# The second pass's tokens turned by transposing transfers instead of by TensorE

## The edit

Pass 1 is no longer turned by TensorE and copied out of PSUM by VectorE. `turn(1)` on SyncE waits until the fold has been computed and for `hb` of pass 1, and issues four transposing transfers into `xT[1]`; it stands behind the wait for the first half of `w_in` and ahead of the loads of the memory rows, of `mem_norm_w`, of the x tiles of pass 2 and of `post_norm_w`. `turned(1)` on VectorE scales `xT[1]` in place and stands behind the gates of pass 0; the first block of pass 1 (`xp0`) waits for it, one of the eight scalings at a time. The counts of the semaphores move by one pass.

```diff
     order = [("params",), ("T", 0), ("first",), ("foldT",)] + blocks("q", 2, 0) + [("fold",)]
-    order += [("t", 1, pr) for pr in range(4)]
     order += blocks("xp", 3, 0) + blocks("xc", 3, 0) + blocks("cg", 3, 0)
...
-                    if name == "xp0" and c == 1 and kb % 2 == 0:
-                        read_out(("t", c, kb // 2))
-                    if name == "xp0" and c > 1:
-                        e.wait_ge(s_xts, KB * (c - 2) + kb + 1)
+                    if name == "xp0" and c > 0:
+                        e.wait_ge(s_xts, KB * (c - 1) + kb + 1)
...
             fold_rows()
             fold_out()
-            for pr in range(4):
-                transposed(1, pr)
             pool_chain(0, 0)
...
             for j in range(3):
                 conv_gate(0, j)
+            turned(1)
             pool_chain(0, 2)
...
             def turn(c):
-                filled(("in", "bg2", c - 2))
+                if c == 1:
+                    for kb in range(KB):
+                        filled(("fold", kb))
+                else:
+                    filled(("in", "bg2", c - 2))
                 for i in range(4):
                     e.wait_ge(s_hb, 4 * c + i + 1)
                     e.dma_start_transpose(out=xT[c % 2][:, :, i * 128:(i + 1) * 128], in_=hb[i][:]).then_inc(s_turned[i], 16)
...
             e.wait_ge(s_wa[KB - 1], 16)
+            turn(1)
             for i in range(2):
                 e.dma_start(out=xr[i][:], in_=rows(mem_d, i)).then_inc(s_mem[i], 16)
```

More of the change, by code:

```diff
@@ L712, in input_scale @@
                 e.wait_ge(s_rsin, i // 2 + 1 if c == 0 else 2 + c)
[L713 to L716, removed]
+                if c == 1 and i == 0:
+                    filled(("t", 0, 3))
+                elif c > 1:
+                    e.wait_ge(s_turned[i], 16 * (c - 1))
                 e.tensor_scalar(out=hb[i][:], in0=xin[i][:], scalar1=rstd_in[:, i:i + 1], scalar2=None,
@@ L720, in transposed @@
             def transposed(c, pr):
-                if c == 1 and pr == 0:
-                    for kb in range(KB):
-                        filled(("fold", kb))
                 b = filled(("t", c, pr))
@@ L732, in turned @@
                 for i in range(4):
-                    e.wait_ge(s_turned[i], 16 * (c - 1))
+                    e.wait_ge(s_turned[i], 16 * c)
                 for kb in range(KB):
```

## The computation

```python
h = rmsnorm(x, pre_w)
xc, bg, cg, gc, xp, gp, q, ga = jnp.split(h @ w_in, splits, axis=-1)
y_conv = bg * short_conv_causal(cg * xc, conv_w)
y_pool = multiscale_pool(xp, pool_w, pool_scale)
y_att = memory_attention(q, rmsnorm(mem, mem_norm_w), w_kv)
y = jnp.concatenate([y_conv * silu(gc), y_pool * silu(gp), y_att * silu(ga)], axis=-1) @ w_out
return x + rmsnorm(y, post_w)
```

## Baseline

| | |
|---|---|
| time, median of 3 runs | 516.3 us (514.58 to 519.28) |
| the profiled execution's own time | 514.37 us |
| its span on the slowest core | 512.8 us (all cores: 505.0 to 512.8) |
| TensorE matmul busy | 466.8 us, 91% |
| VectorE busy | 333.1 us, 65% |
| ScalarE busy | 269.7 us, 53% |
| DMA busy share, 39 to 52 us | 1.04 |
| DMA busy share, 78 to 91 us | 1.04 |
| DMA busy share, 91 to 104 us | 0.55 |
| TensorE busy, 65 to 78 us, and its granted clock | 8.51 of 13 us, 0.74 |
| TensorE busy, 91 to 104 us, and its granted clock | 13.00 of 13 us, 1.00 |

### Its profile

One profiled execution on the slowest core, in us unless ns is written; L12 is line 12 of the kernel. 1 busy time (PEld: TensorE's weight loads), 2 busy tenths in 40 slices (PEclk: granted clock), 3 DMA queues, 4 the chain that ended last, 5 costly groups with the idle time before them and its releaser, 6 DMA issues.

```text
span 512.8 us, 8047 instructions; the slowest of 8 cores (505.0 to 512.8 us)
## 1 busy us (share of the span) xinstructions
PE 466.8 (91%) x2289; PEld 206.8 (40%) x2289; DVE 333.1 (65%) x495; ACT 269.7 (53%) x514; POOL 30.8 (6%) x77
## 2 busy tenths in 40 slices
PE   1456968999999999999999999999999999999991
PEld 1223524444444434444444434443444344443440
DVE  2203576778389828984679738982898557743946
ACT  4433537466655476447564565546644743456241
POOL 1900000110000100010000000010001000000000
PEclk9999979999999999999999999999999999999997
DMA  5999999592215821296117811483128211601156
GB/s 164 201 188 151 214 271 226 128 154 92 83 43 122 255 116 43 94 224 216 43 41 167 284 62 63 111 250 134 42 81 208 82 42 42 196 10 42 42 149 261
DMA packets 44540, 68.46 MB, mean 133 GB/s; under 512 B 27745, under 2 KB 28882, under 8 KB 44498
## 3 DMA queue, kind: packets, MB, share of 16 engines
q1 hardware_dynamic: 40256, 59.02, 38.7%
q0 software_dynamic: 4208, 8.91, 11.3%
q10 hardware_dynamic: 34, 0.01, 0.0%
HBM read 53.78 MB, written 16.78 MB: 138 GB/s over the span
## 4 chain that ended last, share of the span: by engine, by line
PE 78%; DMA 12%; DVE 3%; issue 2%; POOL 2%; ACT 1%; another core or an unknown queue 1%; SPq 0%; DVEq 0%; ACTq 0%; POOLq 0%
PE ps_all L331 54%; PE ps_all L430 19%; DMA w_in_sb<-w_in 9%; PE ps_all L395 2%; DMA xin<-x 2%; PE ps_all L407 2%; DMA xr<-x 1%; DVE tpost L832 1%; DVE xr L837 1%; PE ps_all L413 1%; POOL w_in_sb L908 1%; POOL w_in_sb L910 1%; ACT junk L485 0%; ACT xr L612 0%
## 5 line engine op out<-in xcount | busy, mean ns | idle before, releaser
L331 PE MATMUL ps_all<-xT,w_in_sb 128*128 128x512 bf16 x1344 | 303.7, 382 | 4.7 <-DMA w_in_sb<-w_in 4.5
L331 PEld LDWEIGHTS ps_all<-xT,w_in_sb 128*128 128x128 bf16 x1344 | 129.0, 99 | 167.4 <-issue 24.1
L430 PE MATMUL ps_all<-w_out_sb,YT 128*128 128x512 bf16 x512 | 115.0, 379 | 0.0
L832 DVE SCALAR_TENSOR_TENSOR tpost<-ps_all,rstd_y,postw_bc 128x1024 f32<-128x1024 f32 x32 | 41.0, 1282 | 80.9 <-ACT rstd_y L493 80.5
L430 PEld LDWEIGHTS ps_all<-w_out_sb,YT 128*128 128x128 bf16 x512 | 49.5, 98 | 60.3 <-issue 1.6
L485 ACT ACTIVATE junk<-ps_all 128x1024 bf16<-128x1024 f32 x32 | 32.7, 1023 | 64.5 <-PE ps_all L430 64.5
L837 DVE TENSOR_TENSOR xr<-tpost,xr 128x1024 f32<-128x1024 f32 x32 | 39.2, 1225 | 11.2 <-DVE tpost L832 6.1
L485 ACT ACTIVATE junk<-xin 128x1024 bf16<-128x1024 f32 x32 | 33.7, 1054 | 15.0 <-DMA xin<-x 13.7
L773 DVE SCALAR_TENSOR_TENSOR sB<-sA,wcol 128x525 f32<-128x525 f32 (+1 forms) x48 | 36.5, 760 | 5.0
L480 ACT ACTIVATE E<-ps_all 128x512 bf16<-128x512 f32 x64 | 34.9, 604 | 1.7 <-PE ps_all L395 1.7
L480 ACT ACTIVATE sgc<-ps_all 128x512 f32<-128x512 f32 x24 | 14.1, 597 | 36.2 <-PE ps_all L331 23.7
(11 more groups left out here) (85 smaller groups left out, 338.1 us busy)
## 6 DMA issues: line engine op xcount, KB each, us to landing
xin<-x SPq DMA_DIRECT2D x32, 512.0 KB, 9.4
xr<-x SPq DMA_DIRECT2D x32, 512.0 KB, 10.6
out<-xr SPq DMA_DIRECT2D x32, 512.0 KB, 2.7
w_in_sb<-w_in POOLq DMA_DIRECT2D x8, 416.0 KB, 21.4
w_in_sb<-w_in POOLq DMA_DIRECT2D x8, 288.0 KB, 39.5
w_out_sb<-w_out POOLq DMA_DIRECT2D x5, 256.0 KB, 72.6
E<-w_kv POOLq DMA_DIRECT2D x1, 1024.0 KB, 61.5
xr<-mem SPq DMA_DIRECT2D x2, 512.0 KB, 10.9
```

The lines of the kernel that those rows point to most:

```text
L331: ins = e.matmul(ps[:, b, :], lhsT=weights(name, kb), rhs=xT[c % 2][:, kb, :], start=(kb == 0), stop=(kb == KB - 1))
L430: ins = e.matmul(ps[:, b + half, :], lhsT=YT[c % 2][:, kb, i * 128:(i + 1) * 128], rhs=w_out_sb[:, kb, half * 512:(half + 1) * 512], start ...
L832: e.scalar_tensor_tensor(out=tpost[:].rearrange("p (a f) -> p a f", a=2), in0=ps[:, b:b + 2, :], scalar=rstd_y[:, i:i + 1], in1=postw_bc[: ...
```

## Measured

Run time went up by 5.7%.

| | before | after |
|---|---|---|
| time, median (same chip) | 517.55 us | 546.96 us |
| ratio, 95% interval | | 1.0574 (1.0514 to 1.0635) |
| span of the profiled execution, slowest core | 512.8 us | 546.5 us |
| DMA issue of the loads of the memory rows | 46.84 us | 87.63 us |
| TensorE turns the memory rows | 82.05 us | 100.85 us |

The change makes the kernel 5.7% slower. The last row of the table is 33.7 us later than before, and so is the end of the span (546.5 - 512.8): the whole loss lies ahead of the first output projection.

What follows compares the result with a forecast made beforehand. The prediction took TensorE, 91% busy, to bound the kernel almost everywhere, with full DMA engines in the first 90 us. It summed 516.3 + 4 (keys) + 3 (scalings) to about 523 us, in 8 of 10 cases 516 to 529.

Steps and rivals of the forecast that it cites:

- the one that it named first: SyncE's queue: memory rows and third pass's x queue behind four transposing transfers, 15 to 16 us later; +4 us at the keys.
- They take some 5 us to issue: SyncE's queue, after the fold near 57 us: the four transposing transfers ahead of the loads take some 5 us to issue.
- The later loads give back over half: +4 us at the keys: Before the keys: w_in lands earlier, delayed loads meet less traffic and regain over half of 15 to 16 us, leaving +4 us.
- The eight scalings feed the first block 3 us later: VectorE, behind the last gate near 95.35 us: eight scalings of xT at 348 ns plus gaps delay second pass's first block, +3 us.
- The transposes taken off TensorE give nothing by themselves: TensorE at 57.07 us: removing 32 transposes (1.95 us) gains nothing, as they precede a wait for w_in ending at 70.36 us.

## Looking back

### Why the prediction was right in direction and wrong in size

It said 523 us (516 to 529), some 7 us above the 516.3 us that it started from; the kernel took 546.96 us, against 517.55 us of the kernel before on the same chip, 29.4 us more. The main cause of the outcome is the one that it named first, at several times its size: **the loads of the memory rows and of the third pass's x stand in SyncE's queue behind four transposing transfers, which take 31 us to issue while the weights arrive, so the loads leave at 87.6 instead of 46.8 us, and TensorE waits 28.8 us for the normalized memory rows and, before the keys, 5.1 us more for the copies of the turned memory.** With those loads ahead of the transfers the loss fell from 29.4 to 14.9 us. With no transfer at all, but the loads held back to 78.6 us, it was 16.8 us. Against that run the changed kernel's trace is 9.1 us later at the issue of the memory rows, 9.3 at the keys, 10.3 at the first block of the second pass and 16.9 at the first output projection: the late loads carry through, and the last 6.6 us are added behind that block, where the PSUM wait below stands.

The row of the kernel before that the prediction's price of the issue fits, the four transfers of the third pass:
```profile
101.76 5.37 SPq L943 DMA_TRANSPOSE xT<-hb  x4
```

- **"They take some 5 us to issue"**: the step that failed first. It fits the row above, but there the weights' queue had nothing left to move (over 101.7 to 107.2 us SyncE's queue alone had 78.0% of the engines' time). Beside the weights they took 30.93 us, and beside the weights and the other loads 38.17 us; put behind the last weights they took 5.38 us. Four plain copies of the same bytes, in the same place, took 3.10 us. From 57 to 87 us the 2,262 packets of SyncE's queue moved 0.56 MB in 44.9% of the engines' time, 95 ns a packet (16 x 30 us x 0.449 / 2,262). In the same stretch of the run whose transfers waited for the weights, 3,335 packets moved 0.83 MB in 14.7%, 21 ns a packet. That the issue, and not only the landing, is stretched by this traffic is seen; by what mechanism is not shown. The Trainium skill ("Advanced Engine Details and Errata", X-Bar Transpose) holds transposing transfers on this chip to be as fast as regular ones: the trace disagrees for this stage, where plain rows got 4.14 MB through with the same share. The Trainium skill ("DMA: Bandwidth & Descriptors", Queues, rings and completion order) says that each DMA engine takes turns between the queues packet by packet: the counts fit that, 2,262 small packets on one queue against 2,015 of the weights on the other, if the profile's packets are those that it means, which no run shows.
- **"The later loads give back over half: +4 us at the keys"**: the loads were to meet less traffic and win back most of their delay; this is the second step that failed, and it would have without the first. With the loads only held until the fold ended, and no transfer added, x still took 18 to 28 us to land, the keys started at 96.91 instead of 86.11 us, and the kernel took 7.3 us more. `w_in` did come earlier, but what TensorE gained by that it stood waiting for ScalarE, which waited for x. With four plain copies in the place of the transposing transfers, which leaves the loads at 61 to 67 us as the prediction had them, the loss was 22.5 us; that run also has the copies' own traffic ahead of the loads, the later scaling and the changed banks.
- **"The eight scalings feed the first block 3 us later"**: the mechanism is right, the size a little high. TensorE waited 1.8 us for the first of them, and the eight ran in 2.19 us, 0.27 us apart, closer than the 0.35 us of their listed duration plus gaps that the sum used; the first block ended some 2.1 us later for it.
- **"The transposes taken off TensorE give nothing by themselves"**: right, but not for the reason given. They stood ahead of a wait for `w_in` that was to swallow the gain; that wait was gone, since `w_in` came earlier without the loads beside it. TensorE was done with the blocks ahead of the memory at 72 instead of 82 us (at 73.7 us with the transposes kept and the loads held back to 78.6 us), and stood idle until the memory came.
- **Not in the sum: PSUM.** The four transposes had each taken a bank of the rotation. Without them the second pass's second `gp` block needs a bank that VectorE has not read, a wait of 3.1 us and a lower clock behind it. With the rotation moved on by four the stretch from the second pass's first block to the first output projection took 26.4 instead of 32.7 us on the slowest core, as before the change (26.1).
- **Not in the sum: the clock.** While TensorE waited, the granted clock fell to 0.50; the keys' matmuls took 3.63 instead of 2.07 us.

What stays open: how the remaining 14.9 us, with the transfers behind the loads, divide between the late landing of the turned tokens (a wait of 5.8 us), `w_kv` and `w_in` (3.7 and 2.3 us), the bank (3.1 us) and the clock. The waits are in the trace, but none was taken away by itself there.

### What to carry to other kernels

Read the cost of a transfer's issue from a stage with the same traffic: one form of transfer took 5 us to issue in a calm stretch and 31 to 38 us beside the weights, and everything behind it in that queue paid. Before putting anything ahead of loads in an in-order queue, follow each of those loads to the engine that needs it, since here holding them for 10 to 13 us already cost 7 us. When blocks are taken out of a rotation of buffers, look at which block now gets whose buffer.

### What the runs showed of the hardware

The profile counts a transfer's bytes as they land, and that can mislead. The weights stand in HBM, the chip's memory, as fp32 and are written as bf16. Their queue lands 8.91 MB in the whole execution, which is their size in bf16 (1024 x (2816 + 512 + 1024) values of 2 bytes); but the page of the kernel before has
```profile
HBM read 53.78 MB, written 16.78 MB: 138 GB/s over the span
```
and of that x, read twice, is 33.55 MB and the memory rows and small weights 2.4 MB, which leaves 17.8 MB for the weights: twice what they land. From 57 to 77 us, first before, then with SyncE's loads held back:
```profile
DMA packets 2050, 4.87 MB, mean 243 GB/s; under 512 B 165, under 2 KB 891, under 8 KB 2049
...
q1 hardware_dynamic: 913, 3.29, 54.7%
q0 software_dynamic: 1136, 1.57, 51.0%
```
```profile
DMA packets 1898, 3.21 MB, mean 161 GB/s; under 512 B 122, under 2 KB 1077, under 8 KB 1897
...
q0 software_dynamic: 1897, 3.20, 99.7%
```
The weights' queue alone kept the 16 engines at 99.7% and landed 161 GB/s; shared with SyncE's plain rows, which are fp32 on both sides, the same engines landed 243 GB/s. That looks like room beyond a share near 1. Counted as read none of it shows: 3.29 + 2 x 1.57 = 6.43 MB before and 2 x 3.20 = 6.40 MB with the loads held back, 320 GB/s in both. Holding 3.29 MB of loads back gave the weights 1.63 MB landed, 3.26 MB read: what one queue gave up the other took, byte for byte read. So the loads beside the weights did cost the weights time in this stage, but holding them back cost 16.8 us in all, because TensorE then waited for the loads.
